# Encoder layer with expert retrieval: gather turns moved between stages, one-hots weighted on ScalarE, stored weights used later

## The edit

- Attention of the second request: two turns instead of one stand ahead of `maxima(u + 1)`, one instead of two (none in the last unit) behind it; the low part of a unit's result (`rest`) is taken two units behind instead of one.
- One-hots: the weighted one-hot is made by eight ScalarE activations of 128x128 (a copy scaled by each token's weight) between two high parts, instead of one VectorE product; TensorE waits for both.
- Turns: the projection takes 40 instead of 48 (and in other slabs), the gate 40 instead of 32, the key blocks with one-hots 32 of u and 20 of v instead of 32 and 4, each value pass 58 instead of 66. In the key blocks the last u turn comes at block 17 instead of 23.
- Stored weights of the second half are first used seven blocks behind instead of four.

```diff
-G_TURNS, U_TURNS, V_TURNS = 32, (4, 120), 66
+G_TURNS, U_TURNS, V_TURNS = 32, (20, 120), 58
+QKV_EARLY, QKV_EVEN = (0, 1, 3, 4, 6, 12), (1, 3, 5, 7, 9, 11, 13, 15)
+GATE_SLABS = (0, 2, 3, 5, 7)
-GE_RING, GE_LAG, W_CHUNKS = 8, 4, 4
+GE_RING, GE_LAG, W_CHUNKS = 8, 7, 4
...
+                def weigh_picks(i):
+
+                    act.wait_ge(matched, i + 1)
+                    if i:
+                        act.wait_ge(picks_free, i)
+                    for m in range(SPAN):
+                        ins = act.activation(pick1[:, m, :], match1[:, :, m], ACT.Copy, scale=sel_w[:, SPAN * i + m:SPAN * i + m + 1])
+                    ins.then_inc(weighted, 1)
...
                     turned_hi(g0 + 2 * b, 0, 2 * (b0 + b))
                     if b:
                         activate(b - 1)
+                    weigh_picks(b)
                     turned_hi(g0 + 2 * b + 1, 1, 2 * (b0 + b) + 1)
...
-                    if b == 25:
+                    if b == 19:
                         act.wait_ge(dots_done, 1)
...
-                        turns(r, j % 2)
+                        turns(r, 1 if j in (QKV_EARLY if tiles == 2 else QKV_EVEN) else 0)
...
                     if u:
-                        turns(r, 1)
+                        turns(r, 2)
+                    if u >= 2:
+                        rest(u - 2)
                     if u + 1 < N_UNITS:
                         maxima(u + 1)
-                    turns(r, 2 if u < 14 else 1)
+                    turns(r, 1 if u < 15 else 0)
...
-                    if u:
-                        rest(u - 1)
+                rest(N_UNITS - 2)
                 rest(N_UNITS - 1)
...
-                stream(ph["gate"], r)
+                stream(ph["gate"], r, GATE_SLABS)
...
                     if i:
-                        dve.wait_ge(picks_free, i)
+                        dve.wait_ge(weighted, i)
                     dve.tensor_tensor(match1[:, :, :], iota8[:, :, :], sel_key[:, 0, span].unsqueeze(1).to_broadcast([P, NKEYS, SPAN]),
                                       ALU.is_equal).then_inc(matched, 1)
+                    if i:
+                        dve.wait_ge(picks_free, i)
                     dve.tensor_tensor(pick2[:, :, :], iota[:, :].unsqueeze(1).to_broadcast([P, SPAN, NKEYS]),
-                                      sel_key[:, 1, span].unsqueeze(2).to_broadcast([P, SPAN, NKEYS]), ALU.is_equal)
-                    dve.wait_ge(matched, i + 1)
-                    dve.tensor_tensor(pick1[:, :, :], match1[:, :, :].rearrange("p k m -> p m k"),
-                                      sel_w[:, span].unsqueeze(2).to_broadcast([P, SPAN, NKEYS]), ALU.mult).then_inc(picks_ready, 1)
+                                      sel_key[:, 1, span].unsqueeze(2).to_broadcast([P, SPAN, NKEYS]), ALU.is_equal).then_inc(picks_ready, 1)
...
-                    return min(G_TURNS, (b + 1) * 4 // 3) if b < 27 else G_TURNS + (b - 26) * U_TURNS[0] // 5
+                    return min(G_TURNS, (b + 1) * 9 // 5) if b < 21 else G_TURNS + (b - 20) * U_TURNS[0] // 11
...
                     pe.wait_ge(picks_ready, b + 1)
+                    pe.wait_ge(weighted, b + 1)
```

More of the change, by code:

```diff
@@ L206, in encoder @@
     stash_out, stash_stored, weights_in = S("stash_out"), S("stash_stored"), S("weights_in")
+    weighted = S("weighted")
     u_turned, a_free, c_made, c_hi_ready, c_lo_ready, total_done, y_half = (
@@ L764, in repeat, with stream @@
                         body(i)
-            def stream(ph, r):
+            def stream(ph, r, beside=(1, 3, 5, 7)):
                 def pair(i):
@@ L769, in pair @@
                         split_lo(i * (2 * SPC) + (ph["g0"] + j), j)
-                        turns(r, j % 2)
+                        turns(r, 1 if j % SPC in beside else 0)
                 repeat(r, 0, ph["pairs"], pair)
@@ L1134, in _ @@
                         weigh_span(b - 1)
-                    if h == 0 and b == 27:
+                    if h == 0 and b == 21:
                         dve.wait_ge(gelu_done, 1)
@@ L1139, in _ @@
                     late_turns(due(b))
-                    if h == 0 and b == 23:
+                    if h == 0 and b == 17:
                         assert took[0] == G_TURNS
```

## What the kernel has to compute

```python
h = rms_norm(x, g_mix); proj = h @ w_in          # q, k, v of two mixers, two gates
oa = dilated_window_attention(...)               # 12 heads, 3 groups merged by their log-sum-exp
ob = grouped_query_attention(...)                # 8 query heads, 2 key heads
x = x + (sigmoid(ga) * (oa @ w_br_a) + sigmoid(gb) * (ob @ w_br_b)) @ w_out

h = rms_norm(x, g_ffn); q = h @ w_pq             # 8 heads, product keys: 2 x 128 sub-keys
e, g = top 16 of 128 x 128 experts per head      # 128 experts per token
a = einsum('ckd,cd->ck', u_emb[e], h)
coef = gelu(a) * g
x = x + einsum('ck,ckd->cd', coef, v_emb[e])     # u_emb, v_emb: 16384 x 2048
```

## Where the time went without the edit

| | |
|---|---|
| measured time, median | 3802.95 us |
| profiled execution, its own time | 3799.49 us |
| its span | 3797.7 us |
| mean granted TensorE clock | 0.952 |
| busy share of TensorE, weight load, VectorE, ScalarE, GpSimd | 89%, 80%, 79%, 37%, 19% |
| bytes moved by DMA | 1117.08 MB, 294 GB/s |
| one turn of u on VectorE (mean of 256) | 2284 ns |
| first request's projection, without turns | 25 to 296 us |
| stages of the second request (us from the start), read from the chain | projection 977 to 1272, attention 1280 to 1450, gate 1450 to 1640; top-k with early key blocks 1936 to 2205; key blocks with one-hots 2205 to 2538; first value pass 2538 to 2910; second key pass 2910 to 3413; second value pass 3417 to 3777 |

### One profiled run, no edit

How to read it: one execution, slowest core, us unless ns; L and a number is a source line. 1 busy time by engine, 2 the same in 40 slices (tenths; PEclk the granted TensorE clock), 3 DMA queues, 4 the chain that set the end, 5 groups by cost and what they waited for, 6 DMA issues and landing times.

```text
span 3797.7 us, 55865 instructions
## 1 busy us (share of the span) xinstructions
PE 3362.9 (89%) x21532; PEld 3036.1 (80%) x21534; DVE 2981.3 (79%) x3639; ACT 1414.7 (37%) x1966; POOL 711.7 (19%) x516
## 2 busy tenths in 40 slices
PE   8997998890798648998889999999998999999997
PEld 6875998790676537987889989988777899998876
DVE  4663445548899787788779999989887899999987
ACT  4544443431444313433432333334443233334443
POOL 0000000000122342222211112203222222223321
PEclk9999999995899868999999999999999999999999
DMA  6660655461698888999878877869999999999998
GB/s 204 193 182 22 181 174 190 154 211 67 257 343 320 308 298 316 366 352 366 327 272 315 312 257 280 292 236 384 380 377 395 378 404 405 399 401 376 389 362 320
DMA packets 237677, 1117.08 MB, mean 294 GB/s; under 512 B 25424, under 2 KB 25808, under 8 KB 168400
## 3 DMA queue, kind: packets, MB, share of 16 engines
q1 hardware_dynamic: 149248, 528.55, 39.5%
q0 software_dynamic: 73728, 536.90, 36.7%
q10 hardware_dynamic: 14544, 49.58, 3.5%
HBM read 1096.06 MB, written 18.87 MB: 294 GB/s over the span
## 4 chain that ended last, share of the span: by engine, by line
PE 64%; DVE 22%; DMA 7%; ACT 4%; issue 2%; DVEq 1%; ACTq 0%; SPq 0%; PEldq 0%
PE ps L1203 17%; PE ps L1198 14%; PE ps L1250 13%; PE ps L1445 11%; DVE rows L725 6%; DMA w<-v_emb 4%; PE ps L1237 4%; DVE w_lo L715 3%; DVE w_lo L735 2%; ACT w_hi L346 1%; PE ps L1288 1%; DVE acc L730 1%; DMA coefs<-weights 1%; DMA w<-w_in 1%; DVE pick L1079 1%
## 5 line engine op out<-in xcount | busy, mean ns | idle before, releaser
L715 DVE TENSOR_TENSOR w_lo<-w,w_hi 128x1024 fp32r<-128x1024 f32 x752 | 917.5, 1223 | 559.4 <-ACT w_hi L346 556.6
L346 ACT ACTIVATE w_hi<-w 128x1024 fp32r<-128x1024 f32 x752 | 797.2, 1061 | 1247.5 <-PE ps L1203 387.3
L328 POOL DMA_INDIRECT rows<-u_emb,eidx x256 | 377.2, 1473 | 2056.7 <-DVE dots L725 1127.7
L730 DVE SCALAR_TENSOR_TENSOR acc<-rows,coef,acc 128x2048 f32<-128x2048 f32 x256 | 600.1, 2344 | 2.2 <-DMA rows<-v_emb,eidx 2.2
L725 DVE CUSTOM_DVE_ANT_0 rows<-rows,h 128x2048 f32<-128x2048 f32 x256 | 582.8, 2284 | 2.8 <-ACTq L255 2.8
L328 POOL DMA_INDIRECT rows<-v_emb,eidx x256 | 334.3, 1306 | 994.2 <-DVE acc L730 961.2
L390 ACT ACTIVATE w_hi<-ps 128x1024 fp32r<-128x1024 f32 x256 | 263.0, 1028 | 475.5 <-PE ps L1237 469.6
L735 DVE TENSOR_TENSOR w_lo<-ps,w_hi 128x1024 fp32r<-128x1024 f32 x256 | 312.3, 1220 | 45.6 <-ACT w_hi L390 45.0
L1250 PE MATMUL ps<-ht_hi,w_lo 128*128 128x256 f32 x2048 | 292.5, 286 | 35.9 <-DVE w_lo L735 35.6
L1250 PE MATMUL ps<-ht_hi,w_hi 128*128 128x256 f32 x2048 | 307.7, 293 | 2.4 <-ACT w_hi L390 2.4
L1198 PE MATMUL ps<-w_hi,ht_hi 128*128 128x512 f32 x1024 | 280.3, 396 | 26.6 <-ACT w_hi L346 26.6
(11 more groups left out here) (185 smaller groups left out, 4392.5 us busy)
## 6 DMA issues: line engine op xcount, KB each, us to landing
w<-w_in SPq DMA_DIRECT2D x320, 512.0 KB, 3.8
w<-u_emb SPq DMA_DIRECT2D x256, 512.0 KB, 7.2
w<-v_emb SPq DMA_DIRECT2D x256, 512.0 KB, 7.9
w<-w_out SPq DMA_DIRECT2D x64, 512.0 KB, 4.9
w<-w_pq SPq DMA_DIRECT2D x64, 512.0 KB, 4.7
w<-w_br_b SPq DMA_DIRECT2D x32, 512.0 KB, 4.5
w<-w_br_a SPq DMA_DIRECT2D x16, 512.0 KB, 3.9
weights<-stash ACTq DMA_DIRECT2D x32, 256.0 KB, 5.4
```

Source lines behind the costliest of these rows:

```text
L328: pool.indirect_dma_start(rows[:, n_ % ROWS, :], None, emb, bass.IndirectOffsetOnAxis(ap=eidx[:, t, c:c + 1], axis=0)).then_inc(row_in[n_ ...
L346: act.activation(w_hi[:, j % 2, :, :], w[:, j % RING, :, :], ACT.Copy).then_inc(hi_ready, 1)
L715: dve.tensor_tensor(w_lo[:, j % 2, :, :], w[:, j % RING, :, :], w_hi[:, j % 2, :, :].bitcast(F32), ALU.subtract).then_inc(lo_ready, 1)
L730: dve.scalar_tensor_tensor(acc[:, t, :], row, coef[:, t, c:c + 1], acc[:, t, :], ALU.mult, ALU.add).then_inc(used, 1)
```

## Forecast, written ahead of the run

VectorE, DMA in the value passes and TensorE close behind were taken to limit the kernel in turn; -24 - 14 + 4 - 13 - 5 - 9 + 22 = -39 us gave about 3760 us, 3722 to 3795 eight times in ten.

## Timing with the edit

Slower: a run takes 0.91% more time than it did.

The changed kernel took 3833.89 us (median of 5 runs, 3828.52 to 3851.06) against 3803.99 us: 1.0091 times as long, 95% interval 1.0062 to 1.0119. It is slower by 30 us, where 39 us less had been forecast. The profiled execution took 3828.52 us, its span is 3826.7 us, 29.0 us more than before, and it divides so. A stage begins with the first instruction of the kind in the last column and ends where the next one begins; the last ends with the sum of the second half. The sums run on VectorE, the other instructions named there on TensorE.

What follows compares the result with a forecast made beforehand.

Steps and rivals of the forecast that it cites:

- VectorE idles nearly as long as it saved: One-hot key blocks: VectorE loses 2.05 us weighting per block but waits about as long behind ScalarE's eight copies, 1.5 to 2.3 us.
- the sixteen added turns: One-hot key blocks: sixteen more turns of 2.28 us are 37 us; idle VectorE time takes some, so 22 us lost.
- strongest way to the other side: One-hot key blocks wholly in series: 12.5 us a block, stage 65 us longer, kernel about 3820 us; slower had chance 0.08.
- The first value pass: DMA share 0.98; eight gathers less save 22 us of transfer, of which TensorE's floor leaves 13 us gained.
- The second value pass: Second value pass, also with fewer gathers: 5 us gained.
- The attention: Attention: two turns ahead of the maxima and the later remainder cover most of VectorE's idle 38 us; 24 us gained.
- The projection: Projection: 40 turns instead of 48, mostly away from norm steps; 14 us gained.
- The gate with its eight more turns: Gate: it gets the eight turns taken from the projection and loses 4 us.
- The later use of the stored weights: Stored weights: VectorE waited 9.9 us for them; three blocks more of lag hide 9 us.

## Afterwards

### Why the prediction was wrong

The prediction was 3760 us, and the kernel took 3833.89 us. The main cause is one position in ScalarE's program. The eight small copies that weigh a block's one-hots stand between the block's two high parts, and they wait for a comparison that VectorE makes only after it has the first of them. So VectorE's second low part waits until VectorE's own comparison has passed through ScalarE, 3.26 us in a block, and the key blocks with one-hots take 387.9 us instead of 308.3. With the same copies moved behind the second high part and nothing else altered, that stage took 306.5 us and the kernel 3755.17 us, 0.9876 of the time before. Whether an earlier place of the comparison in VectorE's program does the same was not tried.

That this variant comes within 5 us of the forecast of 3760 us is chance: its one-hot stage is 1.8 us shorter where 22 us more were forecast, and its other stages gave 43 us where 61 were.

**The failed step: "VectorE idles nearly as long as it saved".** The prediction took the 2.05 us weighting per block off VectorE, saw that the next high part now waits behind ScalarE's eight copies, and put the new idle time equal to the saving. So its sum charged only the sixteen added turns, 22 us. Two terms of it were too small.

- The copies were estimated at 1.5 to 2.3 us for eight, from copies of 512 and 1024 float32 elements out of PSUM (TensorE's result memory) with no scale in memory. They took 3.44 us. In the run that varied their form, four that read adjacent elements took 391 ns each and four without the scale 415 ns, against 513 ns: the read of every eighth element costs 122 ns, the scale 98 ns. The size was judged rightly, for the trace before has 128x128 activations without either at 295 ns (`sq<-raw`); the form was not. With the copies alone put on ScalarE in the old kernel, the stage grew by 45.7 us; the sum had zero for this.
- The sixteen turns were charged 22 us, on the ground that VectorE had idle time elsewhere in the stage to take the rest. With the weighting on VectorE as before and the turns moved, the stage grew by 34.8 us, nearly all of the 37 us that sixteen turns last. (With the copies on ScalarE behind the second high part, the same turns cost nothing.)

The two make 80.5 us where 79.6 was measured and 22 was forecast: 58 of the 68 us by which the span's difference, +29.0 us, missed the forecast of -39. Most of the other 10 us are the value passes, below.

The prediction's sum for this stage also left TensorE out. TensorE was busy 301.78 of the stage's 308 us before, so that time taken off VectorE could shorten the stage by some 6 us at most, an estimate; it was worth having only as room for the turns.

**The prediction had the right mechanism in its "strongest way to the other side".** It said that comparison, copies, high part, low part and turns in series would make a block 12.5 us and the stage 65 us longer. Blocks with two turns took 12.2 to 13.0 us, and the stage grew by 79.6. It gave all outcomes on the slower side together a chance of 0.08. The trace before had one part of what was needed to give it more: VectorE was busy 293.98 of 308 us, so that what it waits for in each block lengthens the stage almost at once. Against the 2.05 us saved stood the copies and the high part behind them, 1.03 us, and only the 1.22 us of VectorE's other comparison ran beside them. With the lower estimate of the copies, 1.5 us, that leaves 1.3 us of waiting; with the upper, 2.3 us, it leaves 2.1 us, and the saving is gone; with the 3.44 us measured it is 3.25 us, and 3.26 was measured. A price for an operand read from memory stood in that trace: a 128x256 activation took 469 ns with one (`prob<-ps,ust`, a bias; it also keeps a sum) and 384 ns without (`coefs<-ps`). With those 85 ns, eight copies come to 2.2 to 3.0 us and the waiting to 2.0 to 2.8 us, an estimate: all of the saving or more. A price for the strided read stood in no row found there.

The Trainium skill's page "ScalarE: Activation LUTs", in the section "What ACT_TABLE_LOAD costs", gives 186 ns plus 0.833 ns per element for such an instruction and 93 ns more for an operand read from memory; two such instructions in a row overlap by 93 ns. For 128 elements with a scale that is 386 ns, an estimate by that page; the adjacent copies with a scale took 391 ns, so the trace agrees there. For the form that the change uses, with the strided read, the measurement differs by 127 ns and decides: 513 ns.

**The value passes: all of TensorE's idle time was counted as gain.** The first value pass was forecast to give 13 us, because its DMA share was 0.98, eight gathers fewer are 8.4 MB or 22 us of transfer, and TensorE's 358 us of work leave 13 of these. It gave 2.4 us: the rate fell from 373 to 356 GB/s and the share from 0.98 to 0.95, while TensorE's 358 us of work stayed. In one trace each, the first value pass took 375.2 to 380.0 us with 58 turns (four kernels) and 380.8 and 384.4 us with 66; the means differ by about 5 us. The second value pass shows no gain that is clear of the scatter. The 15 us by which the stretch from 2577 to 2950 us exceeds TensorE's 357.7 us are waits that lighter traffic did not remove (13.5 us in the stretch from 2538 to 2910 us before). What they wait for is in the traces, here of the kernel before, 2539 to 2910 us, and of the changed one, 2577 to 2950 us:

```profile
ACT w_hi L346 <- DMA w<-v_emb: 93.1, 45, 4.3
...
PE ps L1445 <- ACT c_hi L668: 13.7, 9, 4.9
```

```profile
ACT w_hi L349 <- DMA w<-v_emb: 82.1, 36, 4.9
...
PE ps L1459 <- ACT c_hi L681: 8.2, 6, 1.8
```

TensorE waits for the high part of the weights (`c_hi`), which ScalarE makes right behind a high part of a table slab (`w_hi`), and that had mostly waited for the slab to arrive from DRAM. These arrivals still came late with eight gathers fewer.

**What held.** The attention was forecast to give 24 us and gave 27.7 (it took 152.0 to 154.0 us in the traces of the four kernels with the new order, 180.4 and 181.3 us in the two with the old). Before, VectorE waited there for the copied result and for the scores; the groups of the kernel before, 1280 to 1450 us, and of the changed kernel, 1253 to 1406 us, show both waits behind the bar, as idle time before the group:

```profile
L880 DVE CUSTOM_DVE_ANT_0 prob<-ps,mask 128x768 f32<-128x768 f32 x8 | 7.6, 956 | 13.1 <-PE ps L1326 13.0
...
L893 DVE TENSOR_TENSOR ot_lo<-ps,ot_hi 128x256 fp32r<-128x256 f32 x12 | 5.1, 424 | 25.1 <-ACT ot_hi L544 25.1
```

```profile
L893 DVE CUSTOM_DVE_ANT_0 prob<-ps,mask 128x768 f32<-128x768 f32 x8 | 7.6, 952 | 5.4 <-PE ps L1340 5.4
...
L906 DVE TENSOR_TENSOR ot_lo<-ps,ot_hi 128x256 fp32r<-128x256 f32 x12 | 5.0, 419 | 4.0 <-ACT ot_hi L557 4.0
```

The low part of a result taken one unit later no longer waits (25.1 to 4.0 us), and two turns ahead of the maxima cover most of the wait for scores (13.1 to 5.4 us). The projection gave 15.9 us (14 forecast), though part of that is scatter: it took 276.8 to 282.2 us in the four kernels with 40 turns and 292.7 and 288.9 us in the two with 48, about 11 us less by the means. The gate with its eight more turns lost 3.8 together with the branches (4 forecast). The later use of the stored weights gave 6.8 us in the second key pass (9 forecast): VectorE's wait of 9.9 us for them is gone, and that pass took 492.6 to 494.7 us in the four kernels that use the weights seven blocks behind, 500.6 and 502.0 us in the two that use them four behind.

### What to carry to other kernels

Work moved to an idle engine is free only if the busy engine doesn't wait for it in the same step: draw the ring of waits of one block, from the busy engine through the other and back, and add its lengths before counting what was saved. Where an engine takes its instructions in program order, as ScalarE did here, the place of an instruction can be worth more than its length: with the same eight copies a stage took 387.9 us when they stood before one high part and 306.5 us when they stood behind it. Price a small instruction from one that reads its data in the same way, and not from its size alone. And a DMA share near one does not say what less traffic gives: see how much of that stretch another engine's work already fills, and which transfers the waits that are left are for.

### What the runs showed of the hardware

A ScalarE copy of 128x128 from bf16 that reads every eighth element (16 bytes apart) took 513 ns, and 391 ns reading adjacent ones: 122 ns, close to 1 ns per element. The Trainium skill's page "SBUF — State Buffer", section "Door 1: The DMA port swizzle", says that accesses which go to a new 16-byte line each time pay a penalty; this read does so at every element, and the trace agrees: 122 ns for 128 elements. The same note has 8 bf16 as the distance that one can stride for free; here a step of exactly eight was not free, and the measurement decides. Other steps were not tried, so that the 16-byte line is the reason is not shown.

A strided read out of PSUM showed no such price: the copy-out of the one-hot product (`stash`) reads every 128th float32 and took 607 ns for 128x512, where a 128x512 copy of adjacent elements (`sel_key`) took 597 ns in the same stage of the kernel before.

TensorE's granted clock in the one-hot stage was 0.99 before, 0.93 in the changed kernel and 0.99 again with the copies moved behind. These are means over a clock with two levels, 1.2 and 2.4 GHz. In the changed kernel TensorE waited 54.6 us for high parts over the stage. After one such wait of 2.66 us, which ended at 2231.27 us, the granted clock was 0.50 from 2231.4 to 2234.8 us, and eight products that took 1.19 us in the part before took 2.00 us:

```profile
2224.63 1.19 PE L1263 MATMUL ps<-ht_hi,w_hi 128*128 128x256 f32 x8
...
2231.27 2.00 PE L1263 MATMUL ps<-ht_hi,w_hi 128*128 128x256 f32 x8 [2.66 <-ACT w_hi L393]
```
